# A decoder layer's two kinds of attention: one V column projected a tile at a time, its transpose placed later, the first tile's projection in another order, TensorE's tile loop unrolled

**Profile.** How to read it: one execution, slowest core, us unless ns; L and a number is a source line. 1 busy time by engine, 2 the same in 40 slices (tenths; PEclk the granted TensorE clock), 3 DMA queues, 4 the chain that set the end, 5 groups by cost and what they waited for, 6 DMA issues and landing times.

```text
span 1051.7 us, 16615 instructions
## 1 busy us (share of the span) xinstructions
PE 1038.6 (99%) x6118; PEld 923.7 (88%) x6118; DVE 785.5 (75%) x1107; ACT 558.4 (53%) x922; POOL 10.0 (1%) x33
## 2 busy tenths in 40 slices
PE   9999999999999999999999999999999999999997
PEld 7889999998888878888888888889999998888886
DVE  6889888864343789796969889899888865454655
ACT  6634444343333558686869846544444344344645
POOL 1000000000002000000000000000000000000000
PEclk9999999999999999999999999999999999999999
DMA  6353423303323233232312122263423305444002
GB/s 213 94 175 106 135 81 106 98 21 111 95 94 100 61 100 90 62 88 58 85 51 61 56 85 81 83 188 108 134 81 105 97 21 162 144 135 159 1 21 80
DMA packets 99948, 100.59 MB, mean 96 GB/s; under 512 B 6672, under 2 KB 82192, under 8 KB 99888
## 3 DMA queue, kind: packets, MB, share of 16 engines
q1 hardware_dynamic: 99472, 99.47, 31.2%
q10 hardware_dynamic: 416, 0.30, 0.1%
HBM read 94.44 MB, written 2.10 MB: 92 GB/s over the span
## 4 chain that ended last, share of the span: by engine, by line
PE 87%; DVE 6%; ACT 4%; issue 2%; DMA 0%; DVEq 0%; ACTq 0%
PE bank L1758 27%; PE bank L1759 27%; PE bank L1760 27%; PE bank L2100 2%; DVE w_r L1110 1%; PE bank L2115 1%; DVE scratch L1656 1%; ACT scratch L847 0%; DVE big L1436 0%; DVE big L1453 0%; PE bank L2064 0%; ACT scratch L845 0%; DVE big L1433 0%; DMA gains<-in_gains 0%; DVE acc L1130 0%
## 5 line engine op out<-in xcount | busy, mean ns | idle before, releaser
L1110 DVE TENSOR_TENSOR w_r<-w_raw,w_r 128x512 fp32r<-128x512 f32 x204 | 138.0, 688 | 134.2 <-ACT w_r L611 128.6
L1758 PE MATMUL bank<-big,w_r 128*128 128x512 f32 (+1 forms) x676 | 236.1, 349 | 0.1
L1759 PE MATMUL bank<-big,w_r 128*128 128x512 f32 (+1 forms) x676 | 235.1, 348 | 0.0
L1760 PE MATMUL bank<-big,w_r 128*128 128x512 f32 (+1 forms) x676 | 235.0, 348 | 0.0
L611 ACT ACTIVATE w_r<-w_raw 128x512 fp32r<-128x512 f32 x204 | 125.3, 627 | 182.4 <-PE bank L1760 179.1
L1758 PE MATMUL bank<-big,xg 128*128 128x256 f32 (+1 forms) x728 | 214.2, 294 | 0.0
L1760 PE MATMUL bank<-big,xg 128*128 128x256 f32 (+1 forms) x728 | 213.7, 294 | 0.0
L1759 PE MATMUL bank<-big,xg 128*128 128x256 f32 (+1 forms) x728 | 213.7, 293 | 0.0
L666 ACT ACTIVATE xg<-over 128x1024 fp32r<-128x1024 f32 x72 | 75.4, 1055 | 143.4 <-DVE over L1199 90.0
L1758 PE MATMUL bank<-xg,w_r 128*128 128x512 f32 x378 | 150.1, 397 | 0.6 <-DVE scratch L1427 0.6
L1759 PE MATMUL bank<-xg,w_r 128*128 128x512 f32 x378 | 147.4, 390 | 0.0
(11 more groups left out here) (204 smaller groups left out, 1270.1 us busy)
## 6 DMA issues: line engine op xcount, KB each, us to landing
w_raw<-in_ffn_w_down SPq DMA_DIRECT2D x88, 256.0 KB, 2.7
over<-in_ffn_w_gate SPq DMA_DIRECT2D x24, 512.0 KB, 4.1
over<-in_ffn_w_up SPq DMA_DIRECT2D x24, 512.0 KB, 5.4
w_raw<-in_w_in SPq DMA_DIRECT2D x36, 256.0 KB, 3.1
w_raw<-in_ffn_w_up SPq DMA_DIRECT2D x24, 256.0 KB, 2.8
w_raw<-in_ffn_w_gate SPq DMA_DIRECT2D x23, 256.0 KB, 2.8
w_raw<-in_ffn_w_up SPq DMA_DIRECT2D x8, 512.0 KB, 5.8
w_raw<-in_ffn_w_gate SPq DMA_DIRECT2D x8, 512.0 KB, 6.8
```

The costliest lines, as they stand in the source:

```text
L1110: dve.tensor_tensor(w_slot(1, slot, 0, 4 * P), w_raw[:, slot, :], plain(w_slot(0, slot, 0, 4 * P)), SUB).then_inc(w_lo, 1)
L1758: pe.matmul(dst, w_hi_ap, m_hi, start=start, stop=False, skip_group_check=True)
L1759: pe.matmul(dst, w_lo_ap, m_hi, start=False, stop=False, skip_group_check=True)
L1760: return pe.matmul(dst, w_hi_ap, m_lo, start=False, stop=stop, skip_group_check=True)
```

**Old kernel.**

- time, median of 3: 1053.41 us (1053.15 to 1053.46)
- the profiled execution's own time: 1053.56 us
- its span: 1051.7 us
- TensorE (PE) busy: 1038.6 us, 99%
- VectorE (DVE) busy: 785.5 us, 75%
- ScalarE (ACT) busy: 558.4 us, 53%
- the mixer, from the first projection to the output projection: about 359 to 580 us of the span
- PE busy in 401 to 412 us (first softplus sums): 9.77 of 11.00 us
- PE busy in 545 to 565 us (the last tile's beginning): 18.80 of 20.00 us

**Computes.**

```python
proj = h @ w_in                     # 1024 x (6*512 + 8): q_sb k_sb v_sb q_fx k_fx v_fx and the forget gate
fcum = cumsum(log_sigmoid(f_logit + b_forget), axis=1)
# stick-breaking head
z = (q_sb @ k_sb.T) * 64 ** -0.5
log_1m_beta = where(s < t, log_sigmoid(-z), 0.0)
tail = cumsum(log_1m_beta, axis=3, reverse=True) - log_1m_beta
a = where(s < t, exp(log_sigmoid(z) + tail), 0.0)
o_sb = a @ v_sb
# forgetting head
logits = (q_fx @ k_fx.T) * 64 ** -0.5 + fcum[t] - fcum[s]
o_fx = softmax(where(s <= t, logits, -inf)) @ v_fx
out = concat(rms_norm(o_sb), rms_norm(o_fx)) @ w_out
```

**Change tried.** The fox V column (column 5) is no longer projected one tile ahead but in its own tile, in the first place for a projection of the first head. The last tile so has one projection too. `mixer_start` projects 5 columns: the fox q and k, the sb q and k, and the sb V in two units of its own; the forget gate's matmuls are spread between those units, and VectorE and ScalarE change the order of what they do there. The transpose of the fox V moves behind the softplus sums, with its split. TensorE's four tiles are unrolled. Row n of the lists below is a unit of weights; `None` is a unit of the sb V.

```diff
 U_UP = [0, UP_UNITS + DOWN_UNITS + TILES * TILE_UNITS + OUT_UNITS]
 U_DOWN = [u + UP_UNITS for u in U_UP]
 U_MIX = U_DOWN[0] + DOWN_UNITS
+U_TILE = U_MIX + TILE_UNITS - 2
 U_OUT = U_MIX + TILES * TILE_UNITS
 U_PAIR = U_OUT + PARTS
...
-MIX_PAIRS = [(3, 4), (2, 5), (0, 1)]
-MIX_FIRST = [(2, 0), (2, 1), (2, 2), (3, 0), (3, 1), (3, 2), (0, 2), (0, 1), (1, 2), (0, 0), (1, 0), (1, 1)]
-MIX_BANK = [0, 1, 7, 4, 6, 5]
+MIX_PAIRS = [(3, 4), (0, 1)]
+MIX_FIRST = [(2, 0), (2, 1), None, (3, 0), (3, 1), (0, 1), (0, 0), (1, 1), (1, 0), None]
+MIX_V = [u for u, unit in enumerate(MIX_FIRST) if unit is None]
+MIX_BANK = [0, 1, 7, 4, 6]
+TILE_COLS = [[5, 3, 4], [0, 1, 2]]
...
-            for tile in range(1, TILES):
+            def tile_unit(tile, j):
+                c = TILE_COLS[j // 6][j % 6 // 2]
+                kh = j % 2
+                at = 512 * c + (tile if c == 5 else tile + 1) * P
+                u = U_TILE + TILE_UNITS * tile + j
+                load_unit(u, u % SLOTS, w_in[:, 4 * kh:4 * kh + 4, at:at + P], 4)
+            for tile in range(TILES - 1):
                 for j in range(TILE_UNITS):
-                    c, kh = divmod(j, 2)
                     if j == 5:
-                        double_k(tile - 1)
-                    if j == (6 if tile == 1 else 5):
-                        double_fx(tile - 1)
-                    load_unit(U_MIX + TILE_UNITS * tile + j, j % SLOTS,
-                              w_in[:, 4 * kh:4 * kh + 4, 512 * c + tile * P:512 * c + tile * P + P], 4)
+                        double_k(tile)
+                    if j == (5 if tile else 6):
+                        double_fx(tile)
+                    tile_unit(tile, j)
+            tile_unit(TILES - 1, 0)
+            tile_unit(TILES - 1, 1)
             w_out = t["w_out"][0].rearrange("(k p) n -> p k n", p=P)
             for r in range(PARTS):
-                if r == 5:
+                if r == 3:
                     double_k(TILES - 1)
                     double_fx(TILES - 1)
                 row = PART_ROW[r]
...
             def mixer_start():
-                for j in range(EARLY, 9):
-                    ahead(U_MIX, 0, TILE_UNITS, j)
-                    if j == 7:
-                        factor(N_MIX_PRE, 0, bank[2], D)
-                    if j == EARLY:
-                        act.wait_ge(wf_zero, 1)
-                        act.wait_ge(wf_loaded, 16)
-                        act.activation(wf_part[0], wf_raw, ACT.Copy).then_inc(wf_hi, 1)
+                ahead(U_MIX, 0, TILE_UNITS, 7)
+                factor(N_MIX_PRE, 0, bank[2], D)
                 act.sem_inc(a_exp, 1)
                 qk_split(0, 0)
 
...
-                ahead(U_MIX, 0, TILE_UNITS, 9)
...
-                ahead(U_MIX, 0, TILE_UNITS, 11)
+                ahead(U_MIX, 0, TILE_UNITS, 8)
+                ahead(U_MIX, 0, TILE_UNITS, 9)
...
@@ -912,8 +923,9 @@
                                        accum_out=stat[:, 1, b:b + 1]).then_inc(p_exp, 1)
                     if hh == 0:
                         v_split(j, 0)
-                        v_split(j, 1)
                         if not more:
...
+                    if hh == 0:
+                        v_split(j, 1)
                     if hh == 0 and more:
                         unit(0)
                         unit(1)
...
@@ -1453,27 +1482,21 @@
                     dve.tensor_tensor(sp_r[1][:, c], spf[:, c], plain(sp_r[0][:, c]), SUB).then_inc(sp_lo, 1)
 
             def mixer_start():
-                for j in range(EARLY, 9):
-                    ahead(U_MIX, 0, TILE_UNITS, j)
-                    if j == EARLY:
-                        dve.wait_ge(wf_hi, 1)
-                        dve.tensor_tensor(wf_part[1], wf_raw, plain(wf_part[0]), SUB).then_inc(wf_lo, 1)
+                ahead(U_MIX, 0, TILE_UNITS, 7)
                 dve.memset(scan_ones, 1.0).then_inc(f_step, 1)
-                dve.wait_ge(rms_ready, SUM_AT[N_MIX_PRE] + 1)
-                dve.memset(acc[:, 0, :], 0.0).then_inc(acc_zero, 1)
-                dve.memset(acc[:, 1, :], 0.0).then_inc(acc_zero, 1)
 
                 def hold_pair(cp):
                     dve.wait_ge(w_used, U_MIX + MIX_FIRST.index((ORDER[1][-1] // 2, cp)) + 1)
                     for c in MIX_PAIRS[cp]:
-                        hold_tile_column(c, bank[MIX_BANK[c]][:, :], first_v if c in (2, 5) else hold_ready)
-                hold_pair(2)
+                        hold_tile_column(c, bank[MIX_BANK[c]][:, :])
                 dve.wait_ge(f_done, 1)
                 dve.tensor_copy(fl, bank[3][32:32 + HEADS, :]).then_inc(f_half, 1)
                 dve.wait_ge(f_half, 1)
                 dve.tensor_tensor(fz, bank[3][0:HEADS, :], fl, ADD).then_inc(f_half, 1)
                 dve.wait_ge(f_half, 2)
+                dve.wait_ge(rms_ready, SUM_AT[N_MIX_PRE] + 1)
                 dve.tensor_tensor(fz, fz, rms[0:HEADS, 0, :], MUL).then_inc(f4_ready, 1)
+                hold_pair(1)
                 dve.sem_inc(o_added, 1)
                 qk_split(0, 0)
                 hold_pair(0)
@@ -1484,17 +1507,19 @@
                 dve.tensor_tensor(fz, fz, fa, SUB).then_inc(f_step, 1)
                 dve.wait_ge(f_step, 3)
                 dve.tensor_tensor_scan(fl, scan_ones, fz, 0.0, MUL, ADD).then_inc(f_step, 1)
-                ahead(U_MIX, 0, TILE_UNITS, 9)
                 dve.wait_ge(f_act, 4)
                 dve.wait_ge(f_step, 4)
                 dve.tensor_tensor(f4[32:32 + HEADS, :], fl, plain(f4[0:HEADS, :]), SUB).then_inc(f_step, 1)
                 qk_split(0, 1)
-                hold_pair(1)
+                dve.wait_ge(w_used, U_MIX + MIX_V[1] + 1)
+                hold_tile_column(2, bank[MIX_BANK[2]][:, :], first_v)
                 for b in range(3):
                     softplus(0, b)
                 softplus_lo(0)
-                ahead(U_MIX, 0, TILE_UNITS, 10)
-                ahead(U_MIX, 0, TILE_UNITS, 11)
+                ahead(U_MIX, 0, TILE_UNITS, 8)
+                ahead(U_MIX, 0, TILE_UNITS, 9)
+                dve.memset(acc[:, 0, :], 0.0).then_inc(acc_zero, 1)
+                dve.memset(acc[:, 1, :], 0.0).then_inc(acc_zero, 1)
 
             def mixer_tile(j, more):
                 for hh in range(2):
@@ -1511,14 +1536,14 @@
 
                     def unit(x):
                         if more:
-                            ahead(U_MIX + TILE_UNITS, j, TILE_UNITS, 6 * hh + x)
+                            ahead(U_TILE, j, TILE_UNITS, 6 * hh + x)
                         elif x % 2 == 0:
                             part_out(x)
 
                     def project_out(g):
-                        if more:
-                            dve.wait_ge(w_used, U_MIX + TILE_UNITS + 6 * hh + 2 * g + 2 + TILE_UNITS * j)
-                            hold_tile_column(3 * hh + g, G_BANK[:, :])
+                        if more or (hh, g) == (0, 0):
+                            dve.wait_ge(w_used, U_TILE + 6 * hh + 2 * g + 2 + TILE_UNITS * j)
+                            hold_tile_column(TILE_COLS[hh][g], G_BANK[:, :])
 
                     def softmax_max(b):
                         lb, at, w = L_AT[b]
@@ -1539,8 +1564,9 @@
                         dve.tensor_scalar(pr[:, c], pr[:, c], stat[:, 2, b:b + 1], None, MUL).then_inc(p_scaled, 1)
                     if hh == 0:
                         v_split(j, 0)
-                        v_split(j, 1)
                         if not more:
+                            ahead(U_TILE, j, TILE_UNITS, 0)
+                            ahead(U_TILE, j, TILE_UNITS, 1)
                             unit(0)
                     for i, b in enumerate((3, 2, 0)):
                         normalise(i, b)
@@ -1968,32 +2004,54 @@
                     pe.wait_ge(xg_lo, x_at(1, i))
                     for cc in range(2):
                         c = MIX_PAIRS[cp][cc]
-                        if c not in started:
-                            started.add(c)
-                            if MIX_BANK[c] in (4, 7):
-                                pe.wait_ge(ln_done, SUM_AT[N_FFN1_POST] + 2)
-                            if MIX_BANK[c] < 4:
-                                pe.wait_ge(x_ready, updated(1, MIX_BANK[c]))
+                        start(c)
                         last = blocks(bank[MIX_BANK[c]][:, :], (U_MIX + j) % SLOTS, 256 * kk + P * cc,
                                       xg[:, 0, k, :], xg[:, 1, k, :], i == 0, i == DC - 1)
                     if kk == 1:
                         last.then_inc(w_used, 1)
+                def mix_v(j, kk):
+                    k = 4 * (1 - MIX_V.index(j)) + kk
+                    i = ORDER[1].index(k)
+                    pe.wait_ge(w_lo, U_MIX + j + 1)
+                    pe.wait_ge(xg_lo, x_at(1, i))
+                    start(2)
+                    last = blocks(bank[MIX_BANK[2]][:, :], (U_MIX + j) % SLOTS, P * kk,
+                                  xg[:, 0, k, :], xg[:, 1, k, :], i == 0, i == DC - 1)
+                    if kk == 3:
```

(116 more changed lines are left out.)

**Forecast.** The prediction took TensorE to bound the kernel, so only its waits could change. From 1053.4 us, minus 3.9 (last tile), plus 3.5 (start), minus 0.5 (unrolling), it forecast 1052.5 us, 8 times in 10 between 1049.0 and 1056.0.

**Effect.** Change in run time: +0.77%.

The changed kernel takes 1061.74 us (median of 6, 1061.37 to 1062.07), the kernel before 1053.47 us beside it: a ratio of 1.0077, with a 95% interval of 1.0066 to 1.0088. It is 8.3 us slower.

What follows compares the result with a forecast made beforehand.

Steps and rivals of the forecast that it cites:

- Unrolling: TensorE's tile loop: writing out the tiles saves perhaps half a microsecond of loop control and constant waits.
- TensorE's matmuls stay the same and only its waits move: Whole kernel: 24 matmuls move from the mixer's start into the last tile, so only TensorE's few waits change.
- the last tile gains 3.9 us: Last tile's softplus sums: 5.4 us of moved work covers the 2.33 us wait; about 1.6 us of slow clock returns.
- the wait at the start grows by 3.5 us: Row sums to softplus sums: about 8.6 us of matmuls and a 0.5 us transpose leave; the chain shortens 5.5 us.
- The step from the factor to the first scaled columns: Start of the mixer, behind the row sums: the new order shrinks this step from 4.3 us to about 1.5.
- the rest: Same chain at the start: a weight split, a scaled column and the early gate give some 2 to 3 us more.
- The way to the other side: Start's waits fall together, clock loses 1.6 us, VectorE delays last tile another microsecond: 1056 us; slower by over 0.2%: 0.24.

**Why the prediction was wrong.**

**What happened.** The change makes the kernel 8.3 us slower, and the main cause is that it takes work away from the start of the mixer, where TensorE waits for a chain through VectorE and ScalarE, and makes that chain later. The 24 matmuls that left the start had been nearly free there: putting as much unused work back in front of the first scores of the changed kernel cost 0.15 us (1061.89 us in place of 1061.74), and still only 1.1 us (1057.70 in place of 1056.59) once two parts of the old order, the weight splits and the forget gate, were restored. In the last tile they cost 3.4 of their 5.4 us. The new order of the start cost the larger part: with the weight splits one chunk later the kernel took 1058.91 us, with the forget gate back behind the row sums 1060.21 us, with both 1056.59 us, so 5.15 of the 8.3 us are the order's. The 3.1 us that remain are the last tile's part: with both orders mended its stretch is still 3.4 us longer than before, the start is 0.8 us shorter, and 0.6 us lie ahead of and behind the mixer's tiles. Unrolling is not in it: with the loop back the time was 1061.77 us.

**That TensorE's matmuls stay the same and only its waits move: right.** There are 6118 in either trace. From this the prediction reckoned that moved work is free in front of a wait of the last tile and missing in front of one at the start, which is sound; what it had wrong is which waits stand where.

**That the last tile gains 3.9 us: right in kind, 1.9 us too much.** The wait of 2.33 us at the last tile's softplus sums vanished, and with it the slow clock behind it: the granted clock over 565 to 580 us is 1.00 in place of 0.89, and the sums' 20 matmuls take 2.86 us in place of 4.48. But the stretch that holds the added 5.4 us of column grew by 3.4, so 2.0 us were covered. Two new waits took 1.5 us back: 0.37 us before the column, and 1.11 us before the first output part, for the bank that VectorE has to empty of the column first. VectorE works on the softplus and the attention outputs until then, and scales the column out at 572.35 us, when TensorE has already stopped. That reading rests on the trace and the code; no run took this wait away. The other 0.4 us have no row of their own.

**That the wait at the start grows by 3.5 us: this step failed.** The prediction looked at the chain from the row sums (the matmuls that sum the squares for the norm) to the softplus sums. It took 9.1 us of TensorE's work away behind the row sums, 8.6 of matmuls and 0.5 of a transpose, and let the chain get 5.5 us shorter. Up to tile 1's first projection 9.7 us were lost in place of 3.5, in three places. Between the row sums and the softplus sums 5.0 were lost, because the chain got only 4.1 us shorter (25.9 to 21.8, from start to start); the trace has this as 3.2 us more of waits (3.11 and 1.14 in place of 1.02 us) and 1.7 us of slower clock behind the first of them. The step from the factor to the first scaled columns shrank nearly as forecast, from 4.3 to 1.7 us; the rest gave 1.4 in place of 2 to 3. Ahead of the row sums, where the prediction put nothing, 3.7 us were lost to waits for the x chunks (2.7 us of it as listed idle time). Behind the softplus sums 1.0 us was lost: the next wait, for the softmax, grew from 0.22 to 1.25 us. In all the row sums start 7.4 us later, at 388.24 in place of 380.89 us: 3.7 of it for the chunks, 3.2 for the 14 gate matmuls now in front of them, which the forecast had counted, and 0.5 because the mixer began later.

**The x chunks are the largest part that no term of the prediction had.** They are the pieces of the normed input that ScalarE and VectorE hand to TensorE one after the other. The new order makes each weight split beside the x update one chunk earlier, and VectorE works in order: at 365.66 us it had stood 1.27 us for ScalarE's half of the split, which itself had waited 2.08 us for a weight slot that TensorE had not yet let go of; the x chunk behind that split came late, and TensorE then stood idle 0.81 us for it. Each waited for the other. With the splits one chunk later the listed chunk waits fell from 2.7 to 0.4 us, the row sums started at 385.06 us, and the time fell by 2.8 us.

**The forget gate was moved early to shorten the chain, and on the whole did not.** With it back behind the row sums the chain from there was 0.8 us longer (22.6 us), but the row sums came 3.2 us earlier. Early, it stands ahead of the row sums and of VectorE's scaling of the q and k, so the first scores waited 3.1 us for the copy of k. With the gate back behind the row sums that wait was gone, but 1.7 us for the gate's own rows and 1.5 us at the softplus sums took its place, and only 1.5 us came off the time.

**The way to the other side that the prediction named was the right one, and too small.** It said that the waits of the start fall together at the first scores and the softplus sums, that the clock falls behind them, and that VectorE delays the last tile with the added column's splits: 1056 us, by a microsecond or two for each. The waits (3.1 and 1.1 us) and the clock (0.66 over 398 to 403 us, 1.7 us lost) are in the trace; the last tile was delayed by 1.11 us, but by the scaling of the column and not by its splits. What was off is the size of the first, since it was worked out from the row sums on.

**Unrolling: half a microsecond was forecast, none was measured.** No row stood behind that term, and with TensorE's loop put back the time was the same within 0.03 us. Neither trace shows a gap at the tiles' seams but 0.28 to 0.37 us for a scaled column.

**What to carry to other kernels.**

Before work is moved away from a place, ask what it covers there: work in front of a wait can be nearly free (here 5.4 us of it cost 0.15), and a quick test is to put as much unused work back and time it. When the order of a chain changes, follow it from its first input, not from the middle: here the part that was looked at got 4.1 us shorter, and its beginning came 7.4 us later. On an engine that works in order, a step that is put earlier than its buffer comes free holds up what stands behind it, the other engine's input too, and the two can then wait for each other.

**What the runs showed of the hardware.**

- After the wait of 3.11 us in the changed kernel, matmuls of 512 columns started 0.42 to 0.43 us apart in place of 0.227, the lower of the two levels (1.2 and 2.4 GHz), until about 402.4 us; the waits of 0.81 and 1.50 us earlier in the same kernel left the clock of 359 to 385 us at 1.00. With the gate behind the row sums, waits of 1.7 and 1.5 us close together left it at 0.77 over 15 us, which is about 3.5 us lost (0.23 x 15); nearly the same two waits, 1.7 and 1.7 us, with both orders mended left 0.89, so the length of the waits alone does not tell the loss. With the 24 unused matmuls in place of the wait it stayed at 1.00. The Trainium skill, page "TensorE: Matmul & The Clock Gate", section "Part 1: The HAM clock gate", says that the throttled state is the default and that activity releases it, and under "Wait — 56ns, not 53.3ns?" that matmuls of 512 columns start 426.7 ns apart at the lower level and 215.7 at the higher; by that page, the trace agrees on the lower level, and here the higher one gives 227, and the measurement decides.
- A wait that the profile puts down to "issue" can be one for another engine: the 1.11 us before the first output part, which by the code waits for VectorE, ended 0.09 us after VectorE had emptied the bank.
- A wait costs TensorE more than its listed idle time: in the changed kernel the three waits that are listed with 2.7 us for the x chunks set TensorE back by about 3.5 us, by the starts of the matmuls around them (0.79, 1.20 and 1.90 us apart, and 0.31 us to the next one, where 0.227 is usual).
